# The second norm's factor applied after the expert products instead of before them

**Profile.** How to read it: one execution, slowest core, us unless ns; L and a number is a source line. 1 busy time by engine, 2 the same in 40 slices (tenths; PEclk the granted TensorE clock), 3 DMA queues, 4 the chain that set the end, 5 groups by cost and what they waited for, 6 DMA issues and landing times.

```text
span 4285.2 us, 54780 instructions
## 1 busy us (share of the span) xinstructions
PE 4059.3 (95%) x19189; PEld 3472.2 (81%) x19189; DVE 2508.4 (59%) x3563; ACT 1228.4 (29%) x1282; POOL 1137.4 (27%) x742
## 2 busy tenths in 40 slices
PE   7999999887789979999999999999989999999997
PEld 4887666666577768888888888888889999999996
DVE  5226888837653254454566666222237788778874
ACT  3232222234322222222233333222222222222222
POOL 1002334433211144545300000000013454434432
PEclk9999999999899999999999999999999999999998
DMA  3332222342154344554677777876767888787882
GB/s 120 120 114 98 99 99 95 108 152 79 51 171 143 127 142 160 175 167 159 210 238 238 256 240 238 292 219 214 221 233 261 299 308 328 300 326 298 310 317 114
DMA packets 225639, 840.57 MB, mean 196 GB/s; under 512 B 21720, under 2 KB 60136, under 8 KB 157600
## 3 DMA queue, kind: packets, MB, share of 16 engines
q1 hardware_dynamic: 96432, 454.07, 29.2%
q10 hardware_dynamic: 95808, 207.64, 15.6%
q0 software_dynamic: 33328, 178.08, 11.5%
HBM read 753.70 MB, written 220.23 MB: 227 GB/s over the span
## 4 chain that ended last, share of the span: by engine, by line
PE 73%; DVE 12%; issue 6%; DMA 3%; POOL 3%; ACT 2%; DVEq 0%; ACTq 0%; SPq 0%; POOLq 0%
PE mm L1731 18%; PE mm L1732 18%; PE mm L1733 18%; PE pv L1731 3%; PE pv L1733 3%; PE pv L1732 3%; DVE wlo L1037 2%; DMA raw<-stream 2%; POOL el L610 2%; PE sc L1731 1%; PE sc L1733 1%; PE sc L1732 1%; ACT whi L652 1%; DVE acc L1657 1%; DMA gv<-ev_d,idx_v 1%
## 5 line engine op out<-in xcount | busy, mean ns | idle before, releaser
L1037 DVE TENSOR_TENSOR wlo<-raw,whi 128x2048 fp32r<-128x2048 f32 x328 | 753.1, 2296 | 877.8 <-ACT whi L652 876.8
L652 ACT ACTIVATE whi<-raw 128x2048 fp32r<-128x2048 f32 x380 | 727.6, 1915 | 504.7 <-issue 198.3
L1731 PE MATMUL mm<-t_hi,whi 128*128 128x512 f32 x2048 | 798.1, 390 | 0.0
L1732 PE MATMUL mm<-t_lo,whi 128*128 128x512 f32 x2048 | 797.3, 389 | 0.0
L1733 PE MATMUL mm<-t_hi,wlo 128*128 128x512 f32 x2048 | 796.8, 389 | 0.0
L1733 PEld LDWEIGHTS mm<-t_hi,wlo 128*128 128x128 f32 x2048 | 384.4, 188 | 80.7
L1731 PEld LDWEIGHTS mm<-t_hi,whi 128*128 128x128 f32 x2048 | 384.6, 188 | 78.3
L1732 PEld LDWEIGHTS mm<-t_lo,whi 128*128 128x128 f32 x2048 | 384.6, 188 | 77.7
L1731 PE MATMUL mm<-hn_hi,whi 128*128 128x512 f32 x960 | 380.3, 396 | 34.1 <-DVE hn_lo L1073 19.3
L1732 PE MATMUL mm<-hn_lo,whi 128*128 128x512 f32 x960 | 376.5, 392 | 0.0
L1733 PE MATMUL mm<-hn_hi,wlo 128*128 128x512 f32 x960 | 375.9, 392 | 0.0
(11 more groups left out here) (385 smaller groups left out, 7539.7 us busy)
## 6 DMA issues: line engine op xcount, KB each, us to landing
raw<-stream SPq DMA_DIRECT2D x380, 1024.0 KB, 4.9
ev_d<-stream ACTq DMA_DIRECT2D x128, 1024.0 KB, 6.2
up_d<-sgl ACTq DMA_DIRECT2D x128, 256.0 KB, 2.1
g_d<-gst ACTq DMA_DIRECT2D x12, 2048.0 KB, 11.5
gg<-g_d SPq DMA_DIRECT2D x15, 1536.0 KB, 11.5
gl<-up_d SPq DMA_DIRECT2D x120, 192.0 KB, 5.1
spill<-stage ACTq DMA_DIRECT2D x56, 256.0 KB, 2.0
x<-xT SPq DMA_DIRECT2D x4, 1024.0 KB, 9.4
```

Of the source, the lines that this page charges most:

```text
L652: act.activation(whi[:, k, :], raw[:, k, :], ACT.Copy).then_inc(hi_done, 1)
L1037: dve.tensor_tensor(wlo[:, k, :], raw[:, k, :], whi[:, k, :].bitcast(F32), ALU.subtract)\
L1731: pe.matmul(out, lh, rh, start=start, stop=False)
L1732: pe.matmul(out, lh, rl, start=False, stop=False)
```

**Starting point.**

| what | value |
|---|---|
| time, median of 3 runs | 4284.3 us |
| profiled execution: time, span | 4286.74 us, 4285.2 us |
| busy share PE, DVE, ACT, POOL | 95%, 59%, 29%, 27% |
| mean granted TensorE clock | 0.977 |
| PE busy, 1500 to 1560 us | 38.43 of 60 us, granted clock 0.86 |
| PE busy, 1560 to 2900 us | without a gap, granted clock 1.00 |
| a query head (six units), DVE busy in it | 68.0 us, 33.7 us |
| one-hot stage, 2122 to 2690 us | 48 units in 568 us; DVE busy 385.67 us |
| ScalarE, start of a gelu to start of the next rounding in the one-hot stage | 2.1 us (2139.94 to 2142.04) |

**Reference program.**

```python
def rmsnorm(x, g):
    y = xf * lax.rsqrt(jnp.mean(xf * xf, axis=-1, keepdims=True) + EPS)
    return y * g
...
h = h + merged @ w_out
h = h + peer(rmsnorm(h, norm2_g), w_query, key1, key2, expert_u, expert_v)
...
def peer(h, ...):                       # t = h, 8 heads, 128 keys, top 16
    s1, s2 = (t @ w_query) @ key1, (t @ w_query) @ key2
    v1, i1 = top_k(s1, 16); v2, i2 = top_k(s2, 16)
    top_s, pos = top_k(v1 + v2 over all pairs, 16)
    gates = softmax(top_s)
    act = gelu(expert_u[experts] . t) * gates
    out = sum(act * expert_v[experts])
```

**Patch.** The factor `rs` of the second norm (one number per token, the same on all partitions) leaves the operands: `t_hi` and `t_lo` are now the parts of h2 times g2. The sum of squares comes after the first query tile, and the factor is computed while TensorE works on. VectorE multiplies every up tile by `rs` from PSUM into `sgl` (`scaled_up`), and ScalarE's gelu works in place on `sgl` after that. Four transposes (one per block of 128 tokens) bring `rs` to the partitions (`rst`), and the differences of scores are multiplied by it ahead of the softmax's exponential. The order of the picks doesn't depend on a positive factor per token.

```diff
@@ -64,7 +64,7 @@
 HALF_PI = (1.5703125, 4.837512969970703125e-4, 7.54978995489188216e-8)
 NEG_BIG = -3.0e38
 
-S5_STEPS, ML_STEPS, PK_STEPS, PICK_STEPS = 164, 23, 67, 64
+S5_STEPS, ML_STEPS, PK_STEPS, PICK_STEPS = 164, 23, 68, 65
 
 
 def build(nc, a, out_d):
@@ -183,6 +183,7 @@
         pos = S("pos", [P, TB, TOPK], U32, 198.75)
         ab_u = S("ab_u", [P, 2, TB, TOPK], U32, 199)
         ab = S("ab", [P, 2, TB, TOPK], F32, 199.5)
+        rst = S("rst", [P, TB], F32, 200.5)
         ge = S("ge", [P, TB, TOPK], F32, 200)
         gz = S("gz", [P, 2, TB], F32, 200.25)
         slot = S("slot", [P, 3, TB, PH, TOPK], F32, 176)
@@ -279,6 +280,7 @@
         idx_done, el_in, ac_done, acc_done = sem("idx_done"), sem("el_in"), sem("ac_done"), sem("acc_done")
         gv_in = [sem(f"gv_in{i}") for i in range(3)]
         acct_done, acct_free = sem("acct_done"), sem("acct_free")
+        rs_ready, rst_done, gelu_done = sem("rs_ready"), sem("rst_done"), sem("gelu_done")
         gn_in, upn_in = sem("gn_in"), [sem("upn_in0"), sem("upn_in1")]
         ev_out = sem("ev_out")
         fin_done, fin_out = sem("fin_done"), sem("fin_out")
@@ -552,14 +554,11 @@
 
             pool.wait_ge(proj_free, O_UP)
             pool.dma_start(h2_d, h2[:]).then_inc(h2_out, 16)
+            next_lo(U_HEAD // 2, 0)
             pool.wait_ge(khi_done, 1)
+            pool.wait_ge(alo_done[1], KC)
             pool.tensor_tensor(key_lo[:], key_raw[:], key_hi[:].bitcast(F32), ALU.subtract).then_inc(klo_done, 1)
-            next_lo(U_HEAD // 2, 0)
-
-            with pool.Fori(0, KC // 2) as p:
-                pool.wait_ge(ahi_done, KC + 2 * p + 2)
-                pool.tensor_tensor(t_lo[:, 2 * p + 1, :], xt[:, 1, :], t_hi[:, 2 * p + 1, :].bitcast(F32),
-                                   ALU.subtract).then_inc(alo_done[1], 1)
+
             def indices(hd):
                 for r in range(2):
                     pool.wait_ge(eq_done, 2 * hd + r + 1)
@@ -868,13 +867,14 @@
                     act.wait_ge(proj_free, O_WO + 2 * p + k + 1)
                     act.activation(sq[:, k, :], h2[:, 2 * p + k, :], ACT.Square).then_inc(sq_done, 1)
 
+            g2 = vec[:, V_G2:V_G2 + KC]
+            act.wait_ge(proj_done, O_UP)
+            for d in range(KC):
+                act.wait_ge(proj_free, O_WO + d + 1)
+                act.activation(t_hi[:, d, :], h2[:, d, :], ACT.Copy, scale=g2[:, d:d + 1]).then_inc(ahi_done, 1)
+                if d == 7:
+                    next_hi(U_HEAD // 2, 0, (proj_done, O_UP))
             root(1)
-            next_hi(U_HEAD // 2, 0, (proj_done, O_UP))
-            with act.Fori(0, KC // 2) as p:
-                for k in range(2):
-                    met()
-                    act.wait_ge(xn_done, KC + 2 * p + k + 1)
-                    act.activation(t_hi[:, 2 * p + k, :], xt[:, k, :], ACT.Copy).then_inc(ahi_done, 1)
 
 
 
@@ -888,10 +888,9 @@
             def stored_up(half, k):
 
                 n = 2 * half + k
-                act.wait_ge(proj_done, O_UP + n + 1)
-                act.wait_ge(up_out[k], 16 * half)
-                act.activation(sgl[:, k, :], mm[k][:], ACT.Gelu_apprx_tanh).then_inc(proj_free, 1)
                 act.wait_ge(proj_free, O_UP + n + 1)
+                act.activation(sgl[:, k, :], sgl[:, k, :], ACT.Gelu_apprx_tanh).then_inc(gelu_done, 1)
+                act.wait_ge(gelu_done, n + 1)
                 act.dma_start(up_d[n], sgl[:, k, :]).then_inc(up_out[k], 16)
 
             def queries(hd, first=False):
@@ -926,10 +925,10 @@
                 ups(hd)
             for jj in range(4):
                 next_hi((U_FILL + jj) // 2, jj % 2, (proj_done, O_UP + N_FILL + jj))
+                if jj == 1:
+                    softmax_exp(PH - 1)
                 stored_up((N_FILL + jj) // 2, jj % 2)
                 gather_rows(PH, jj)
-                if jj == 1:
-                    softmax_exp(PH - 1)
                 if jj == 2:
                     for v in range(3):
                         act.wait_ge(tr_done, v + 1)
@@ -1481,17 +1480,19 @@
                     dve.tensor_tensor(h2[:, 2 * p + k, :], mm[k][:], xres[:, k, :], ALU.add).then_inc(proj_free, 1)
 
 
+            for d in range(KC):
+                dve.wait_ge(ahi_done, KC + d + 1)
+                dve.scalar_tensor_tensor(t_lo[:, d, :], h2[:, d, :], vec[:, V_G2 + d:V_G2 + d + 1],
+                                         t_hi[:, d, :].bitcast(F32), ALU.mult, ALU.subtract).then_inc(alo_done[d % 2], 1)
             norm_scale(1)
-
-            with dve.Fori(0, KC // 2) as p:
-                for k in range(2):
-
-                    dve.wait_ge(alo_done[k], KC // 2 + p)
-                    dve.scalar_tensor_tensor(xt[:, k, :], h2[:, 2 * p + k, :], cols(V_G2, KC)[:, 2 * p + k, :], rs[:],
-                                             ALU.mult, ALU.mult).then_inc(xn_done, 1)
-                dve.wait_ge(ahi_done, KC + 2 * p + 1)
-                dve.tensor_tensor(t_lo[:, 2 * p, :], xt[:, 0, :], t_hi[:, 2 * p, :].bitcast(F32), ALU.subtract)\
-                    .then_inc(alo_done[0], 1)
+            dve.sem_inc(rs_ready, 1)
+
+            def scaled_up(half, k):
+
+                n = 2 * half + k
+                dve.wait_ge(proj_done, O_UP + n + 1)
+                dve.wait_ge(up_out[k], 16 * half)
+                dve.tensor_tensor(sgl[:, k, :], mm[k][:], rs[:], ALU.mult).then_inc(proj_free, 1)
 
 
             def top16(one, vals, vo_, io_):
@@ -1510,19 +1511,22 @@
                         .then_inc(qlo_done, 1)
 
             def picks(one, hd):
+                scaled_up(2 * hd, 0)
                 for k in range(2):
                     dve.wait_ge(sco_done, 2 * hd + k + 1)
                     carrier()
                     for tb in range(TB):
                         top16(one, sb_[k][:, tb * NKEY:(tb + 1) * NKEY], v12[:, k, tb, :], i12u[:, k, tb, :])
                     dve.tensor_copy(i12[:, k, :, :], i12u[:, k, :, :]).then_inc(sco_free, 1)
+                    scaled_up(2 * hd + (k + 1) // 2, (k + 1) % 2)
                 one(dve.tensor_tensor(cand[:], v12[:, 0, :, :].unsqueeze(3).to_broadcast([P, TB, TOPK, TOPK]),
                                       v12[:, 1, :, :].unsqueeze(2).to_broadcast([P, TB, TOPK, TOPK]), ALU.add),
                     apart=True)
                 for tb in range(TB):
                     top16(one, cand[:, tb, :, :].rearrange("p a b -> p (a b)"), tv[:, tb, :], pos[:, tb, :])
 
-                dve.tensor_tensor(ge[:], tv[:], tv[:, :, 0:1].to_broadcast([P, TB, TOPK]), ALU.subtract)\
+                one(dve.tensor_tensor(ge[:], tv[:], tv[:, :, 0:1].to_broadcast([P, TB, TOPK]), ALU.subtract))
+                dve.tensor_tensor(ge[:], ge[:], rst[:].unsqueeze(2).to_broadcast([P, TB, TOPK]), ALU.mult)\
                     .then_inc(gsub_done, 1)
 
                 one(dve.tensor_scalar(ab_u[:, 0, :, :], pos[:], 4, None, ALU.logical_shift_right), wait=False)
@@ -1533,6 +1537,7 @@
                     dve.tensor_tensor(eqs[r], iota[:, 0:TOPK].unsqueeze(1).to_broadcast([P, TB * TOPK, TOPK]),
                                       ab[:, r, :, :].rearrange("p b k -> p (b k)").unsqueeze(2)
                                       .to_broadcast([P, TB * TOPK, TOPK]), ALU.is_equal).then_inc(eq_done, 1)
+                scaled_up(2 * hd + 1, 1)
 
             def gates(one, hd):
 
@@ -1548,6 +1553,8 @@
 
             one, count = stepper(pk_step, 0)
             query_lo(0)
+            dve.wait_ge(rst_done, 1)
+            dve.tensor_copy(rst[:], dn[:].rearrange("p (b t) -> p b t", b=TB)[:, :, 0])
             picks(one, 0)
             assert count[0] == PICK_STEPS, count
             with dve.Fori(1, PH) as hd:
@@ -1557,7 +1564,10 @@
                 picks(one, hd)
                 assert count[0] == PK_STEPS, count
             one, count = stepper(pk_step, PICK_STEPS + PK_STEPS * (PH - 1))
+            scaled_up(N_FILL // 2, 0)
             gates(one, PH - 1)
+            scaled_up(N_FILL // 2, 1)
+            scaled_up(N_FILL // 2 + 1, 0)
 
 
             dve.wait_ge(trc_done, 3)
@@ -1612,18 +1622,21 @@
             dve.wait_ge(glo_done, 1)
             dve.wait_ge(lo_done, U_HOT + 1)
             hot_rows(0, 0)
+            scaled_up(N_FILL // 2 + 1, 1)
             with dve.Fori(0, BLOCKS // 2 - 1) as r:
                 for i in range(8):
                     m = U_HOT // 2 + 4 * r + i // 2
                     next_lo(m, i % 2)
                     hot_rows(8 * r + i + 1, (i + 1) % 2)
                     gather(8 * r + i, i // 4, i % 4)
+                    scaled_up(N_HOT // 2 + 4 * r + i // 2, i % 2)
             for i in range(8):
                 r = BLOCKS // 2 - 1
                 next_lo(U_HOT // 2 + 4 * r + i // 2, i % 2)
                 if i < 7:
                     hot_rows(8 * r + i + 1, (i + 1) % 2)
                 gather(8 * r + i, i // 4, i % 4)
+                scaled_up(N_HOT // 2 + 4 * r + i // 2, i % 2)
 
 
             def gate(par, v, n):
@@ -1684,9 +1697,11 @@
```

(19 more changed lines are left out.)

**Outcome.** Change in run time: +2.1%.

The changed kernel takes 4374.16 us (median of 4 runs, 4373.18 to 4379.72) against 4285.22 us before in the same comparison: ratio 1.0211, 95% interval 1.0198 to 1.0223, so 89 us slower. Slower was forecast, but with 4342 us the loss was put at 58 us, and the time lies above the range.

A forecast was written before the change was run, and what follows sets the result against it. TensorE was taken to set the time from the output projection to the end of the expert tiles. The terms, start, heads with filling tile, and one-hot stage, gave 4284 - 27 + 37 + 48 = 4342 us, range 4316 to 4368 us.

The forecast's parts named there:

- the first query tile no longer waits for the norm: Start: without the factor, the first query tile ends near 1510 us instead of 1538.4, 27 us won.
- The sixteen subtractions that make the low part: First query tile: sixteen roundings and subtractions of 0.6 to 0.7 us each run beside the tile.
- the second query tile's weights are 4.8 us late: Heads: weights ready at 1747.2 us, wanted by TensorE at 1742.4; 37 us lost over seven heads and the first filling tile.
- The eighth place: Filling tiles: beside the seven heads, the first filling tile was also to lose 4.8 us.
- this standing is all that a head loses: Heads: the loss was counted only as TensorE's 4.8 us wait for weights, within the 37 us term.
- a circle through rounding, rest, one-hot rows, gathering, scaling, gelu and the next rounding: One-hot stage: chain of 12.9 us against 11.8 us of TensorE per unit, 48 us lost over 48 units.
- the 5 us that were taken off as slack: One-hot stage: about 5 us of slack subtracted from the loss over 48 units, leaving 48 us.
- the strongest way to the other side: Whole kernel: VectorE's scalings fit its idle time, nothing new waits, only the start counts: 4257 us; chance of faster 0.07.

**Why the prediction was right in direction and too low in size.**

The main cause of the 89 us: the scaling was put between TensorE's result and ScalarE's gelu, and ScalarE has the rounding of coming weights behind that gelu. ScalarE waits for VectorE, the weights come late, TensorE stands. With ScalarE's order changed in the heads alone the kernel took 4321.87 us, in the one-hot stage alone 4316.65, in both 4261.6 us, against 4374.16 with the change as made and 4285 to 4287 before; VectorE had the same instructions in the same order in all four. Two losses, 55.6 us in the heads and filling tiles and 58.0 us in the one-hot stage, stand against 22.8 us won at the start. The Trainium skill, "TensorE: Matmul & The Clock Gate", section on the architectural detail of the array, says that ScalarE's and VectorE's queues are strictly first in, first out. The trace agrees: the rounding that TensorE needs next started 2.4 us after the start of a gelu in front of which ScalarE had idled 12.4 us for VectorE; set ahead of that gelu it started 10.4 us before it.

Step by step:

- That the first query tile no longer waits for the norm, worth 27 us: right in kind, measured 22.8 us (first score product at 1537.2 instead of 1560.0 us). What the sum missed is an overlap. The sixteen subtractions that make the low part were taken as 0.6 to 0.7 us each, and fourteen came every 0.66 us; but the ninth took 4.58 us, as it started while GpSimd made the rest of a weight unit (1503.26 to 1507.84 us) and ended at 1508.40, after it. TensorE stood 2.55 us for it, and the tile ended at about 1514 and not 1510 us. The other 1.5 us, by an estimate, lie in the tile's first half: from 1498.6 to 1505.9 us the granted clock was 0.77, and 24 matmuls took 7.3 us where 24 of 0.23 us make 5.5. That the ninth subtraction was held by GpSimd is read from the trace; no run moved it away. The profile before held such a pair of rows, an instruction of VectorE that outlasted GpSimd's beside it:

```profile
1503.73 4.75 POOL L549 TENSOR_TENSOR wlo<-raw,whi 128x2048 fp32r<-128x2048 f32 x1 [1.35 <-ACT whi L652]
1504.16 4.87 DVE L1049 TENSOR_TENSOR rs<-rs,nt 128x512 f32<-128x512 f32 x1
```

- That in a head the fourth scaling comes behind the picks and the second query tile's weights are 4.8 us late, at eight places: right. TensorE stood up to 4.6 us, 31.4 us in seven heads and 4.4 us at the filling tile, 35.8 us where 37 were forecast (eight times 4.8 us are 38.4; the sum had 37). The eighth place was the second filling tile, not the first.
- That this standing is all that a head loses: this step failed. The heads and filling tiles lost 48.6 + 7.0 = 55.6 us. The sum had no term for TensorE's clock. In six of the seven heads and at the filling tile TensorE stood 4.4 to 4.6 us; over the next 4.9 us its granted clock was 0.50 to 0.52, the lower of its two levels (1.2 against 2.4 GHz), and matmuls followed each other every 0.43 instead of 0.23 us: twelve of them, about 2.4 us a head. (In the first of the seven it stood 3.9 us, and the clock over the next 4.9 us was 0.65.) When the scaling alone came earlier and the standing shrank to 1.4 us on the mean, the clock was 1.00 in the tile behind it and the head lost 1.7 us instead of 6.9. The same page of the Trainium skill, in the part on the clock gate, calls the lower level the idle state; the low clock right behind the standing agrees with that. The profile before had shown it too: behind 13.4 us of standing, at the first query tile, matmuls started 0.42 us apart.

```profile
1511.96 0.76 PE L1731 MATMUL pv<-t_hi,whi 128*128 128x512 f32 x1 [13.44 <-DVE t_lo L1493]
...
1512.53 0.63 PE L1732 MATMUL pv<-t_lo,whi 128*128 128x512 f32 x1
...
1512.95 0.63 PE L1733 MATMUL pv<-t_hi,wlo 128*128 128x512 f32 x1
```

- That the one-hot stage gets a circle through rounding, rest, one-hot rows, gathering, scaling, gelu and the next rounding, of 12.9 us against TensorE's 11.8: right in mechanism, 48 us forecast and 58.0 measured. Three units of four take 12.8 to 13.0 us; the fourth, which also issues the store of the gates between gelu and rounding, takes 13.6 to 14.0 us. That store was left out of the sum: about 0.9 us at twelve places, some 11 us by an estimate from these rows, which is about what the term lacked. No run shows by itself the 5 us that were taken off as slack.
- That the strongest way to the other side is scalings that fit into idle time, 4257 us: this did not happen, but it names what was in reach. VectorE did have the time, and with ScalarE's order mended the kernel took 4261.6 us, 0.6% under the one before (ratio 0.9939, 0.9922 to 0.9955).

The sum forecast 58 us, the two profiled executions differ by 86.5. Of the 28.5 us between, 18.6 are the term of heads and filling tiles, 10.0 that of the one-hot stage and 4.2 that of the start; the rest of the kernel took 4.3 us less, for which no run gives a cause. So the step that failed most is that a head loses only what TensorE stands: the slower clock behind the standing was left out.

**What to carry to other kernels.**

Putting one more engine between a result and its consumer cost nothing here by its busy time; look at what stands behind the consumer in its own queue. Here moving the next rounding in front of a gelu that may wait turned 89 us lost into about 25 us won. When a new wait of several microseconds falls on TensorE, price the slower clock behind it too, from a place in the same trace where it stood. And price an instruction of VectorE that starts beside one of GpSimd from a row where the two met.

**What the runs showed of the hardware beyond what was expected.**

A standing of 4.6 us cost 6.9 us a head, and one of 1.4 us only 1.7 us; in the one-hot stage, with 45 waits of at most 1.9 us, the clock was 0.99 from 2165 to 2770 us (it fell to the lower level twice, at 2476 and 2582 us, each time within 1 us behind a wait of 1.85 us). So here the same lateness was dearer in one piece than in many.

Some instructions of VectorE that start while GpSimd makes the rest of a weight unit end just after it, however short they are alone: the subtraction of the low part took 4.58 us instead of 0.74, the differences of scores 4.2 us instead of 0.23 with the rounding put forward in the heads. Others do not: beside GpSimd's rest from 1724.90 to 1729.52 us in the kernel before, the picks (MAX8, FIND_INDEX8) kept their 0.43 and 0.42 us. The first of the two held instructions cost 2.55 us of TensorE's standing, the second nothing, as nothing waited for it.
